# Dense blocks by row tile, the next norm's transposes inside them, and norm scales at evictions and weight splits

## The edit

- A dense block finishes one row tile over both its units before the next tile, in banks 0 to 3; transposes go to banks 4 and 5, logits to bank 6. Only the two feature-major blocks keep the old order.
- Transposes of the next norm take the residual `H` itself and stand in the middle of the following tile. The row scale (`rstd`) is applied where ScalarE evicts the block, and the gain in the split of the weights, per partition. Ahead of the experts the normed rows are still written, for the gather.
- The router's weights are scaled by the gain and split to 20 high and 20 low columns; logits are formed token-major for each tile, and VectorE applies `rstd` and bias.
- `WL` is written over `raw` (now 6 slots, `WH` 4), and a slot is loaded again when its matmuls are done.
- GLA: the transposes of E3 stand ahead of r1, and a gate tile is transposed as soon as it is ready. SGU: products and layer norm are interleaved by tile.

```diff
-RAW = 4
-SPLIT = 3
+RAW = 6
+SPLIT = 4
...
+        def gain_at(u):
+            for layer in range(2):
+                if isinstance(u, int) and PG[layer] <= u < PG[layer] + 4:
+                    return KD * G_PLE[layer] + 4 * ((u - PG[layer]) % 2)
+            if isinstance(u, int) and SV[0] <= u < SU[3] + 2:
+                return KD * G_MIX[1] + 4 * ((u - SV[0]) % 2)
+            return None
...
-                sp.wait_ge(S["lo_ready"], u - RAW + 1)
+                sp.wait_ge(S["unit_used"], u - RAW + 1)
...
+                    if gain_at(u) is None:
+                        last = self.eng.activation(WH[:, ss, :], raw[:, rs, :], ACT.Copy)
+                    else:
+                        if u == PG[0]:
+                            self.eng.wait_ge(S["gain_cols_ready"], 1)
+                        for k in range(4):
+                            c, g = slice(k * 512, (k + 1) * 512), gain_at(u) + k
+                            last = self.eng.activation(WH[:, ss, c], raw[:, rs, c], ACT.Copy,
+                                                       scale=gain_cols[:, g:g + 1])
+                    last.then_inc(S["hi_ready"], 1)
                 else:
                     self.eng.wait_ge(S["hi_ready"], u + 1)
-                    self.eng.tensor_tensor(WL[:, ss, :], raw[:, rs, :], WH[:, ss, :], ALU.subtract)\
-                        .then_inc(S["lo_ready"], 1)
+                    if gain_at(u) is None:
+                        last = self.eng.tensor_tensor(WL[:, rs, :], raw[:, rs, :], WH[:, ss, :], ALU.subtract)
+                    else:
+                        for k in range(4):
+                            c, g = slice(k * 512, (k + 1) * 512), gain_at(u) + k
+                            last = self.eng.scalar_tensor_tensor(
+                                out=WL[:, rs, c], in0=raw[:, rs, c], scalar=gain_cols[:, g:g + 1],
+                                in1=WH[:, ss, c], op0=ALU.mult, op1=ALU.subtract)
+                    last.then_inc(S["lo_ready"], 1)
...
+            def transpose_tile(n, t, source):
+                for half in range(2):
+                    if n == 0:
+                        bank = ps[4 + 2 * (t % 2) + half]
                         if t >= 2:
+                            pe.wait_ge(S["xt_lo"], 2 * (t - 2) + half + 1)
+                    else:
+                        bank = ps[4 + half]
+                        pe.wait_ge(S["xt_lo"], 8 * n + 2 * t - 1 + half)
+                    for q in range(4):
+                        last = pe.transpose(bank[:, q * P:(q + 1) * P], source(t, 4 * half + q), ident)
+                    last.then_inc(S["xt_pe"], 1)
...
+            def block_tile(u0, n_xt, t, middle=None):
+                rows = slice(t * P, (t + 1) * P)
+                for half in range(2):
+                    u = u0 + half
+                    s, r = u % SPLIT, u % RAW
+                    if t == 0:
+                        pe.wait_ge(S["lo_ready"], u + 1)
+                    pe.wait_ge(S["xt_lo"], 8 * n_xt + 2 * t + half + 1)
+                    if half == 1 and middle:
+                        middle()
+                    for k in range(4):
+                        kk, c = 4 * half + k, slice(k * 512, (k + 1) * 512)
+                        last = mm3(pe, ps[t][:, :], XTH[:, kk, rows], XTL[:, kk, rows], WH[:, s, c], WL[:, r, c],
+                                   half == 0 and k == 0, half == 1 and k == 3)
+                    if t == NT - 1:
+                        last.then_inc(S["unit_used"], 1)
+                    elif half == 1:
+                        last.then_inc(S["tile_done"], 1)
...
+            transpose_gated(0)
+            transpose_gated(1)
+            for t in range(NT):
+                block_tile(GO0, 1, t)
+                if t + 2 < NT:
+                    transpose_gated(t + 2)
...
+            def logits(layer, n_xt, t):
+                pe.wait_ge(S["xt_lo"], 8 * n_xt + 2 * t + 2)
+                rows = slice(t * P, (t + 1) * P)
                 for k in range(KD):
-                    last = mm3(pe, ps[4][:, :], RWH[:, k, :], RWL[:, k, :], XTH[:, k, :], XTL[:, k, :],
-                               k == 0, k == KD - 1)
-                last.then_inc(S["logits_formed"], 1)
-                pe.wait_ge(S["logits_copied"], layer + 1)
+                    last = pe.matmul(ps[6][:, 40 * t:40 * t + 40], XTH[:, k, rows], RW2[:, k, :], start=k == 0,
+                                     stop=k == KD - 1, skip_group_check=True)
+                    if k < KD - 1:
+                        pe.matmul(ps[6][:, 40 * t:40 * t + 20], XTL[:, k, rows], RW2[:, k, 0:20], start=False,
+                                  stop=False, skip_group_check=True)
+                    if k == KD - 2:
+                        pe.matmul(ps[6][:, 40 * t:40 * t + 20], XTL[:, k + 1, rows], RW2[:, k + 1, 0:20], start=False,
+                                  stop=False, skip_group_check=True)
+                last.then_inc(S["router_done"], 1)
+            def routed_block(layer, name, free_name, u0, n_xt, n_norm):
+                def transpose_rows(t):
+                    wait_freed(pe, name, t)
+                    transpose_tile(n_norm, t, residual)
                 for t in range(NT):
-                    last = pe.transpose(ps[6][:, t * 20:(t + 1) * 20], SG[0:20, t * P:(t + 1) * P], ident[0:20, 0:20])
-                last.then_inc(S["router_done"], 1)
+                    wait_freed(pe, free_name, t)
+                    block_tile(u0, n_xt, t, (lambda: transpose_rows(t - 1)) if t else None)
+                    if t == 1:
+                        pe.wait_ge(S["rw_lo"], layer + 1)
+                    if t >= 1 and t < NT - 1:
+                        logits(layer, n_norm, t - 1)
...
+                transpose_rows(NT - 1)
+                logits(layer, n_norm, NT - 2)
+                pe.wait_ge(S["pt_lo"], layer + 1)
+                pe.wait_ge(S["lo_ready"], u + 1)
+                up(0, (0,))
+                logits(layer, n_norm, NT - 1)
...
-            def ple(layer, n_xt):
-                transposes(n_xt, 4, hn, rows(2 if layer == 0 else 5))
-                dense(f"pg{layer}0", PG[layer], 0, n_xt, lambda j: None)
-                dense(f"pg{layer}1", PG[layer] + 2, 4, n_xt, xt_free(n_xt))
...
+            def ple(layer, n_xt, after_next):
+                def transpose_combined(t):
+                    wait_combined(pe, layer, t)
+                    transpose_tile(n_xt, t, residual)
+                transpose_combined(0)
+                transpose_combined(1)
+                for t in range(NT):
+                    block_tile(PG[layer], n_xt, t)
+                    if t + 2 < NT:
+                        transpose_combined(t + 2)
+                for t in range(NT):
+                    wait_freed(pe, f"pg{layer}0", t)
+                    block_tile(PG[layer] + 2, n_xt, t, (lambda: after_next(t - 1)) if t else None)
+            def transpose_embedded(t):
+                pe.wait_ge(S["ple_added"], 4 + t + 1)
+                transpose_tile(4, t, residual)
...
+            def square(m, t, junk):
                 if m:
-                    act.wait_ge(S["rows_ready"], 4 * m)
-                link(act.activation(junk, H[:, t, :], ACT.Square, accum_out=square_sum[:, t:t + 1]))
...
+            def routed_norm(m, n, name, u0):
+                split.to(u0 + AHEAD - 1)
+                warm_sqrt()
+                for t in range(NT):
+                    wait_freed(act, name, t)
+                    if t == NT - 1:
+                        high(n, t)
+                    square(m, t, junk3[:, :])
+                    tile_root(m, t)
+                    if t < NT - 1:
+                        high(n, t)
...
+                def gate_out(c):
+                    def body(j, bank):
                         if c == 1:
                             act.wait_ge(S["ple_added"], 8 * layer + j + 1)
-                        return act.activation(GT[:, j, :], bank[:, :], ACT.Sigmoid)
-                    dense_out(f"pg{layer}{c}", PG[layer] + 2 * c, 4 * c, body)
...
+                def embedded(t):
+                    act.wait_ge(S["ple_added"], 8 * layer + 4 + t + 1)
+                    square(m + 1, t, junk3[:, :])
+                    if layer:
+                        tile_root(m + 1, t)
+                    elif t < NT - 1:
+                        high(n + 1, t)
...
+            def tile_rstd(m, t):
+                dve.wait_ge(S["rms_ready"], rms_count(m, t))
+                link(dve.reciprocal(rstd[:, m, t:t + 1], root[:, m, t:t + 1]))
+            def batch_rstd(m):
+                dve.wait_ge(S["rms_ready"], rms_count(m, 0))
+                dve.reciprocal(rstd[:, m, :], root[:, m, :]).then_inc(S["rstd_ready"], 1)
...
+            def logits_out(layer, m, t):
+                dve.wait_ge(S["router_done"], 4 * layer + t + 1)
+                at = S_RB + 80 * layer + 20 * t
```

(171 more changed lines are left out.)

520 lines of the change are left out of this document (223 added, 297 removed).

## What the kernel has to compute

```python
def rms_norm(x, g):
    return x * lax.rsqrt(jnp.mean(x * x, axis=-1, keepdims=True) + NORM_EPS) * g

def reference(x, p, ...):
    h = x
    for i in range(DEPTH):
        hn = rms_norm(h, norm_mix_g[i])
        h = h + (gla_mixer(hn, ...) if i % 2 == 0 else sgu_mixer(hn, ...))
        h = h + hier_moe(rms_norm(h, norm_ffn_g[i]), ...)     # top-1 of 4 groups, top-2 of its 4 experts
        h = h + (p[i] @ ple_w_up[i]) * sigmoid(rms_norm(h, norm_ple_g[i]) @ ple_w_gate[i])
    return rms_norm(h, final_norm_g)
```

## Where the time went without the edit

| what | value |
|---|---|
| time, median of 3 | 1491.46 us (1491.28 to 1499.95) |
| profiled execution, span | 1491.5 us |
| TensorE (PE) busy | 1336.6 us, 90% |
| TensorE weight loads (PEld) busy | 1067.0 us, 72% |
| VectorE (DVE) busy | 917.9 us, 62% |
| ScalarE (ACT) busy | 750.8 us, 50% |
| mean granted TensorE clock | 0.945 |
| WH split, ACT, of one unit | 1917 ns |
| WL split, DVE, of one unit | 2288 ns |
| a unit's load, issue to landing | 6.9 us median |
| bytes moved, mean rate | 311.24 MB, 209 GB/s |

### Its profile

One profiled execution on the slowest core, in us unless ns is written; L12 is line 12 of the kernel. 1 busy time (PEld: TensorE's weight loads), 2 busy tenths in 40 slices (PEclk: granted clock), 3 DMA queues, 4 the chain that ended last, 5 costly groups with the idle time before them and its releaser, 6 DMA issues. The chain is left out here.

```text
span 1491.5 us, 16355 instructions
## 1 busy us (share of the span) xinstructions
PE 1336.6 (90%) x5884; PEld 1067.0 (72%) x5884; DVE 917.9 (62%) x890; ACT 750.8 (50%) x794; POOL 223.0 (15%) x186
## 2 busy tenths in 40 slices
PE   5999989879999999568999999997999999997576
PEld 4778757667888778457788888875788888873265
DVE  5352344478999999565414824356799989880163
ACT  4642213447777777444335223233677777761142
POOL 0000000002233442210000000001133233210110
PEclk8999989889999999879999999998999999998879
DMA  7133202338999999833221322232699999996311
GB/s 306 49 113 107 77 0 85 113 114 330 367 381 373 377 375 378 306 126 125 91 95 57 142 85 99 99 127 73 260 387 385 363 382 371 365 341 283 129 54 56
DMA packets 54199, 311.24 MB, mean 209 GB/s; under 512 B 10624, under 2 KB 10752, under 8 KB 21632
## 3 DMA queue, kind: packets, MB, share of 16 engines
q1 hardware_dynamic: 36864, 260.13, 46.6%
q0 software_dynamic: 15552, 37.77, 6.9%
q10 hardware_dynamic: 1728, 12.58, 2.1%
HBM read 305.21 MB, written 24.12 MB: 221 GB/s over the span
## 5 line engine op out<-in xcount | busy, mean ns | idle before, releaser
L300 DVE TENSOR_TENSOR WL<-raw,WH 128x2048 fp32r<-128x2048 f32 x242 | 550.4, 2288 | 310.3 <-ACT WH L297 309.0
L297 ACT ACTIVATE WH<-raw 128x2048 fp32r<-128x2048 f32 x242 | 462.6, 1917 | 325.8 <-PE bank L245 265.5
L243 PE MATMUL bank<-WH,XTH 128*128 128x512 f32 x1216 | 484.7, 399 | 10.9 <-issue 5.8
L244 PE MATMUL bank<-WL,XTH 128*128 128x512 f32 x1216 | 477.9, 393 | 0.0
L245 PE MATMUL bank<-WH,XTL 128*128 128x512 f32 x1216 | 477.7, 393 | 0.0
L243 PEld LDWEIGHTS bank<-WH,XTH 128*128 128x128 f32 x1216 | 231.4, 190 | 66.5 <-DVE WL L300 8.7
L245 PEld LDWEIGHTS bank<-WH,XTL 128*128 128x128 f32 x1216 | 230.8, 190 | 49.6
L244 PEld LDWEIGHTS bank<-WL,XTH 128*128 128x128 f32 x1216 | 231.2, 190 | 46.1
L385 PE MATMUL bank<-con,HN 128*128 128x128 f32 x192 | 38.3, 373 | 79.9 <-DVE HN L1084 71.1
L243 PE MATMUL bank<-WH,ATH 128*128 128x512 f32 x256 | 104.9, 410 | 4.9 <-DVE ATL L1370 4.9
L244 PE MATMUL bank<-WL,ATH 128*128 128x512 f32 x256 | 103.3, 404 | 0.0
(11 more groups left out here) (224 smaller groups left out, 1206.6 us busy)
## 6 DMA issues: line engine op xcount, KB each, us to landing
raw<-in_weight_stream SPq DMA_DIRECT2D x242, 1024.0 KB, 6.9
WX<-in_weight_stream ACTq DMA_DIRECT2D x8, 1024.0 KB, 8.5
Y<-y POOLq DMA_DIRECT2D x12, 512.0 KB, 6.0
hn<-HN POOLq DMA_DIRECT2D x8, 512.0 KB, 2.9
WOV<-in_weight_stream ACTq DMA_DIRECT2D x4, 1024.0 KB, 13.1
gain<-in_gains POOLq DMA_DIRECT2D x7, 512.0 KB, 3.6
H<-in_x SPq DMA_DIRECT2D x4, 512.0 KB, 6.6
WOV<-y POOLq DMA_DIRECT2D x4, 512.0 KB, 8.9
```

Source lines behind the costliest of these rows:

```text
L243: pe.matmul(dst, ah, bh, start=start, stop=False)
L244: pe.matmul(dst, ah, bl, start=False, stop=False)
L297: self.eng.activation(WH[:, ss, :], raw[:, rs, :], ACT.Copy).then_inc(S["hi_ready"], 1)
L300: self.eng.tensor_tensor(WL[:, ss, :], raw[:, rs, :], WH[:, ss, :], ALU.subtract)\
```

## A guess before measuring

It took the kernel to be bound by TensorE's order, with idle time at the norms between dense blocks and at the routing. Gains of 12 + 24 + 9 + 4 + 1 = 50 us gave 1441 us, range 1424 to 1466.

## Timing with the edit

Change in run time: -2.7%.

| | before | after |
|---|---|---|
| time, median | 1493.49 us (1491.28 to 1499.95, 4 runs) | 1454.17 us (1449.60 to 1461.62, 4 runs) |
| ratio to the kernel before, 95% interval | | 0.9732 [0.9707, 0.9758] |
| profiled execution, span | 1491.5 us | 1459.8 us |

The changed kernel is faster by 2.7%, 39.3 us at the medians. (The table of the kernel before gives the median of three of its four executions, 1491.46 us.) Its profiled execution is the slowest of its four; the span fell by 31.7 us there, the median by 39.3.

What follows compares the result with a forecast made beforehand.

Steps and rivals of the forecast that it cites:

- The sum's largest term: Norm behind the experts, twice: raw transposes need only the combined row, so the gate block starts earlier; 12 us each, 24.
- The norm ahead of the SGU: In 700:710 TensorE works 4.31 us of 10, at clock 0.83; about 9 us go.
- The norm and logits ahead of the router: Twice: most transposes and logits move inside the block, 8 us left behind it and 5 inside; about 6 us each, 12.
- The gated rows: Transposes of gated rows were to give 1 or 2 us; the sum counts 1.
- The tail: Kernel's end, 1478.9 to 1491.5: loses about 4 us, as three tiles are finished early.
- The expert stages: Stretch 360:600: should stay as long as before, with DMA at 0.99 beside a full TensorE.
- The strongest way to the other side: Expert units: with DMA full, landings lengthen and held slots starve the split; 58 us, making 1500; slower by over 1%: 0.03.

Runs made afterwards that it cites:

- the three experiments: On the changed kernel: all four combined tiles transposed first, 1472.37 us; normed rows restored with tile order kept, 1459.76 us; splits moved behind the extra-rounds list, 1447.52 us.

## Looking back

### Why the prediction was right, and where it missed

The kernel went from 1493.49 to 1454.17 us; 1441 was forecast, with 1424 to 1466 as the range. 39 us came out, not 50. The change mainly pays because the dense block behind the experts (the gate of the embedding) starts as soon as its first two row tiles are there: undoing that order alone cost 18.2 us.

**The main cause.** The sum's largest term said that the gate block behind the experts would start 12 us earlier net in each layer, as raw residual rows can be transposed as soon as they are combined. PE reached the block 14.4 and 13.9 us earlier, and some 2 us of transposes moved into it: the term was right in size. Its reason was only half right. It counted from the second tile's combine, so the new order is in its number, but the reason that it names is the rows that need no statistics; the runs show that the order is the larger part. With the order alone undone, all four row tiles transposed ahead of the block, the gate started 10.6 and 10.5 us later and the kernel took 1472.4 us. With the normed rows alone restored and the tile order kept, it started 3.7 and 3.6 us later and the kernel took 1459.8 us.

The kernel before stood still for row tile 2, 7.26 us in one wait, with everything needed for tiles 0 and 1 in place. Two things made that tile late. Its expert results are loaded into tile 0's buffer and so only when tile 0 is combined: in the run with the order undone GpSimd issued that load 0.3 us behind this combine, and it landed 5.4 us later, 1.33 us after VectorE was ready for it. And the two instructions that combine tile 2 took 5.35 us there, where the same instruction takes 1.28 us otherwise; GpSimd's two adds of 128 x 1024 for the last tile ran beside them. In all six profiled kernels this pair took 4.5 to 6.7 us beside those adds. That they slow each other is read from the traces and wasn't tried alone.

**The norm ahead of the SGU**, put at 9 us: the stretch from the gate block to the SGU's first block went from 59.1 to 51.8 us. That is 7.3, with the 2 us of the previous term's transposes inside it, so some 9.3. Right in size.

**The norm and logits ahead of the router**, put at 12 us in all: 8.6 came. The forecast took 19 us behind the block, left 8 there and put 5 inside the block. Behind it the stretch fell from 19.4 to 8.4 us in layer 0 and from 18.4 to 8.0 in layer 1, as forecast. The step that failed is the 5 us inside: the block grew from 21.9 to 28.3 us in both layers, by 6.4. One tile's eight transposes take 0.8 to 1.0 us of PE's time and its sixteen small matmuls 1.7 us, and three tiles of transposes and two of logits moved in. That the 19 us were right is partly luck: the forecast put the end of the block at 281 and the last logits at 300, and PE's timeline shows 277.3 and 296.7, as many of the matmuls that it counted to the block stand behind the logits. The gated rows, put at 1 or 2 us of gain, also moved two tiles of transposes inside their block, which grew by 2.3 us.

**What was left out: the end of the routing.** The forecast has no term for the stretch from the logits to the first expert matmul. It got 4.4 and 5.1 us longer, the largest single miss. The change moved two weight splits on VectorE (the subtraction that gives `WL`, 2.29 us each) right behind the slot tables, and a third ahead of the first gathered rows. GpSimd's 128-element copy of the gather's column then took 2.06 us instead of 0.18, the gather's issue 2.26 instead of 1.35, and PE waited 8.19 us for the gathered rows instead of 5.58. With the list of extra rounds put ahead of those splits, and the third split behind the gathered rows, copy and issue took 0.18 and 1.38 us, the stretch was 2.2 and 2.9 us shorter, and the kernel took 1447.5 us (1446.6 to 1454.3, which overlaps the changed kernel's 1449.6 to 1461.6). So the splits' place is shown for about half of the loss; in that run PE still waited 6.56 us for the gathered rows, and for the rest the cause stays open. The Trainium skill, page "SBUF — State Buffer", section "Who interferes with whom", says that a VectorE instruction with two SBUF inputs contends with a GpSimd instruction that reads SBUF, and that such contention is an exclusive lock. The trace agrees: the copy that began at 305.80 ended at 307.86, some 2.3 us after the split of 305.54 began, which is the 2.29 us that one split takes.

**The tail**, put at 4 us: 1.0 came. Three tiles are indeed finished early, but each now needs a root between two sigmoids, and so two table loads of 1.28 us. ScalarE's timeline of the kernel after, at the end:

```profile
1446.46 1.06 ACT L851 ACTIVATE junk<-H 128x1024 f32<-128x1024 f32 x1 [1.49 <-DVE H L1576]
1447.43 0.19 ACT L851 ACTIVATION_READ_ACCUMULATOR junk<-H 128x1 f32 x1
1447.63 1.28 ACT L854 ACT_TABLE_LOAD   x1
1448.93 0.20 ACT L854 ACTIVATE root<-square_sum 128x1 f32<-128x1 f32 x1
1449.15 1.28 ACT L1117 ACT_TABLE_LOAD   x1
1450.44 0.69 ACT L1117 ACTIVATE Y<-bank,rstd 128x512 f32<-128x512 f32 x1
```

The last matmul ends at 1448.26, but its sigmoid starts at 1450.44 and not at once. Before, four sigmoids ran in a row and one table load followed. The Trainium skill, page "ScalarE: Activation LUTs", section "What ACT_TABLE_LOAD costs", gives about 1283 ns for such a load; the trace agrees with 1.28 us.

**The expert stages**, said to stay: 299.2 and 299.1 us became 301.6 and 299.8. In layer 0 PE had transposed the last expert's activations at 607.2 instead of 610.3 and waited 6.10 us there for their low part instead of 2.57: the splits run one unit further ahead now, and ScalarE stood 1.95 us for the load of a gate unit and then split it, and VectorE behind it, ahead of these activations. That is read from the trace; the wait is 9.3 us in all with the buffers alone, where the stages are not longer. The strongest way to the other side, slots held until their matmuls are done, did not come true: with those buffers alone in the kernel before it took 1488.3 us, 0.4% less. Its largest part, 3.2 us in the extra rounds behind the experts of layer 1, does not show in the changed kernel.

**What came unasked: GLA, the mixer of layer 0.** Its projections at the kernel's start ended 6.9 us earlier, of which 5.1 are two waits that became one of 1.13 us. One was of 2.66 us ahead of block q, for ScalarE's copies of v0, which stood behind a softplus; the other of 3.54 us ahead of block k, put down to nothing that the profile shows. That is read from the two traces and wasn't tried alone. The attention behind them took 58.6 us in the profiled run of the changed kernel, 4.0 more than before, at a granted clock of 0.80 for 0.90. In the three experiments that have the same instructions there it took 51.5, 51.9 and 53.7 us. So those 4 us are not the change's, and they may be most of the gap between the span's fall (31.7 us) and the median's (39.3); the other executions left no trace to show it.

Added up in the profiled runs, the forecast's terms at the gate, the SGU, the router and the tail brought some 43 us of the 49 that it gave them. Stretches that it put at nothing took 13 us back (the end of the routing 9.5, the expert stages with the extra rounds 3.8), and the earlier end of the projections, which it did not foresee, gave about half of that back. So a part of the 39 us is luck.

### What to carry to other kernels

- Where a block needs rows that arrive one tile after another, let it start behind the first tiles and put the later transposes between its tiles; that was worth 10.5 us a layer here, the removal of the statistics from the path 3.7.
- When work is moved on one engine, ask what starts beside it on the others: here a GpSimd copy of 0.18 us that feeds a gather took 2.06 beside a 2.29 us subtraction on VectorE, and the wait showed up on TensorE. Moving the subtractions gave back 2.2 and 2.9 us of the 4.4 and 5.1 lost.
- Work moved "inside" a busy block is paid in full: count its instructions at their pitch. The block ahead of the router grew by 6.4 us, from transposes and from matmuls of 20 or 40 columns at about 0.11 us each.

### What the runs showed of the hardware that was not expected

- The same GLA attention, of many short matmuls with gaps, took between 51.5 and 58.6 us in four profiles, with mean granted clocks from 0.93 down to 0.80; in windows of 5 us the clock lies between 0.50 (1.2 GHz) and 1.00 (2.4 GHz):

```profile
170.24:221.75 51.51, 43.07 (x185) 29.08 (x185) 23.20 (x55) 11.12 (x41) 1.06 (x2) 0.93 0.07 26
```

  This is the stretch in the run with all tiles first; that of the changed kernel stands above. VectorE's busy time in it is the same, 23.2 and 23.3 us; what differs is that of PE and its weight loads. Why the clock fell lower in one execution than in another stays open.
- VectorE's combine of a 128 x 1024 row tile with the experts' results took 1.28 us an instruction, but a pair of them took 4.5 to 6.7 us in every profile where GpSimd's adds of the same size ran beside it.
- A TensorE matmul of 40 columns and one of 20 columns both follow the one before after 0.11 us, half of the 0.23 us of one with 512 columns. PE's timeline of the kernel after, in the logits of tile 0:

```profile
266.60 0.26 PE L586 MATMUL bank<-RW,XTL 128*128 128x20 f32 x1
266.71 0.27 PE L583 MATMUL bank<-RW,XTH 128*128 128x40 f32 x1
266.82 0.26 PE L586 MATMUL bank<-RW,XTL 128*128 128x20 f32 x1
```
